# Where the first rotation tables stand in the sync queue of a state-space layer

**Trace summary.** The page is one execution under the profiler, slowest core; times in us unless marked ns, Lnnn a source line. Parts: engine busy times, 40 slices in busy tenths (PEclk is TensorE's granted clock), DMA queues, the critical chain, the costliest instruction groups (busy, mean ns, idle before and its releaser), DMA issues. The chain is left out here.

```text
span 1830.8 us, 26254 instructions; the slowest of 8 cores (1815.2 to 1830.8 us)
## 1 busy us (share of the span) xinstructions
PE 1626.4 (89%) x11282; PEld 1502.5 (82%) x11282; DVE 713.3 (39%) x1247; ACT 422.8 (23%) x648; POOL 497.7 (27%) x336
## 2 busy tenths in 40 slices
PE   4657777869999899999999999999989999777997
PEld 2334554669998799999999999999979999466997
DVE  5667777812114652323232323231374111473102
ACT  2213232332114522121212121212152000151100
POOL 3723113012332443333333333323432121320000
PEclk9978888979999899999999999999999999798998
DMA  8378778650110111111111111111111021427970
GB/s 226 102 211 249 236 235 265 201 163 25 47 47 24 47 47 47 47 47 47 47 47 47 48 46 52 43 59 50 41 47 47 30 78 58 119 93 231 294 280 13
DMA packets 139750, 186.66 MB, mean 102 GB/s; under 512 B 6129, under 2 KB 96593, under 8 KB 139636
## 3 DMA queue, kind: packets, MB, share of 16 engines
q1 hardware_dynamic: 121108, 170.98, 30.2%
q10 hardware_dynamic: 16496, 7.87, 1.8%
q0 software_dynamic: 2032, 6.13, 1.1%
HBM read 170.64 MB, written 1.72 MB: 94 GB/s over the span
## 5 line engine op out<-in xcount | busy, mean ns | idle before, releaser
L1096 PE MATMUL ps<-hhi,first_whi 128*128 128x344 f32 x1344 | 436.3, 325 | 11.9 <-DVE first_wlo L1081 8.3
L1097 PE MATMUL ps<-hhi,first_wlo 128*128 128x344 f32 x1344 | 431.5, 321 | 0.0
L1098 PE MATMUL ps<-hlo,first_whi 128*128 128x344 f32 x1344 | 431.4, 321 | 0.0
L1096 PEld LDWEIGHTS ps<-hhi,first_whi 128*128 128x128 f32 x1344 | 255.1, 190 | 14.5 <-DVE first_wlo L1081 8.6
L1097 PEld LDWEIGHTS ps<-hhi,first_wlo 128*128 128x128 f32 x1344 | 254.7, 190 | 1.2 <-issue 0.7
L1098 PEld LDWEIGHTS ps<-hlo,first_whi 128*128 128x128 f32 x1344 | 254.7, 190 | 0.0
L1096 PE MATMUL ps<-kk,first_whi 128*128 128x344 f32 x768 | 247.1, 322 | 1.7 <-POOL first_wlo L1081 1.1
L1098 PE MATMUL ps<-kk,first_whi 128*128 128x344 f32 x768 | 245.5, 320 | 0.0
L1097 PE MATMUL ps<-kk,first_wlo 128*128 128x344 f32 x768 | 244.4, 318 | 0.0
L1081 POOL TENSOR_TENSOR first_wlo<-first_wraw,first_whi 128x2048 fp32r<-128x2048 f32 x26 | 120.2, 4624 | 255.8 <-ACT first_whi L1075 255.8
L1559 DVE SCALAR_TENSOR_TENSOR pair<-ps,pair 128x344 f32<-128x344 f32 x96 | 49.6, 517 | 292.3 <-ACT pair L1466 290.9
(11 more groups left out here) (438 smaller groups left out, 2276.1 us busy)
## 6 DMA issues: line engine op xcount, KB each, us to landing
ring<-w_ada_in SPq DMA_DIRECT2D x43, 1024.0 KB, 8.5
e_raw<-mlp_w_in SPq DMA_DIRECT2D x32, 1024.0 KB, 16.2
wraw<-mlp_w_in SPq DMA_DIRECT2D x16, 1024.0 KB, 5.5
first_wraw<-mlp_w_in SPq DMA_DIRECT2D x16, 1024.0 KB
r_rot<-both SPq DMA_DIRECT2D x32, 256.0 KB, 3.9
ring<-w_ada_kv_in SPq DMA_DIRECT2D x8, 1024.0 KB, 8.9
first_wraw<-w_kv_in SPq DMA_DIRECT2D x6, 1024.0 KB
wada<-w_ada_in SPq DMA_DIRECT2D x5, 1024.0 KB, 15.6
```

The costliest lines, as they stand in the source:

```text
L1096: pe.matmul(out, lhs[0], rhs[0], start=first, stop=False)
L1097: pe.matmul(out, lhs[1], rhs[0], start=False, stop=False)
L1098: return pe.matmul(out, lhs[0], rhs[1], start=False, stop=last)
```

**Old kernel.**

| What | us |
|---|---|
| Median of 3 runs | 1833.25 (1829.35 to 1834.38) |
| The profiled execution | 1832.57, span 1830.8 on its slowest core |
| First operation of the state-space block | 77.8 |
| First tables complete on GpSimd | 96.3 |
| First scan begins on VectorE | 107.7 |
| Busy, 105 to 120 us | PE 7.94, DVE 11.99, ACT 2.71, POOL 7.22 |
| Busy, 150 to 200 us | PE 38.70, DVE 38.23, ACT 16.91, POOL 7.98 |
| Share of the transfer engines, 96 to 105, 105 to 120, 150 to 200 us | 1.05, 0.24, 0.82 |

**Reference program.**

```python
def _ssm_mixer(u, h0_re, h0_im, lam_re, lam_im, log_dt, b_re, b_im, c_re, c_im, d_skip, w_glu_a, w_glu_b):
    ...
    bu_r = jnp.einsum('btgh,gph->btgp', uf, bbr)
    bu_i = jnp.einsum('btgh,gph->btgp', uf, bbi)
    ...
    # per group of 16 channels: 64 complex states, s[t] = a * s[t-1] + bu[t]
    _, _, sr, si = lax.associative_scan(_ssm_combine, (a_r, a_i, xr, xi))
    ...
    y = (jnp.einsum('btgp,ghp->btgh', sr, c_re.astype(f32))
         - jnp.einsum('btgp,ghp->btgh', si, c_im.astype(f32))
         + d_skip.astype(f32).reshape(SSM_GROUPS, SSM_GROUP) * uf)
    g = jax.nn.gelu(y)
    out = (g @ w_glu_a) * jax.nn.sigmoid(g @ w_glu_b)

def _trunk(x, c, h0_re, h0_im, attend, p):
    sc = jax.nn.silu(c)
    for layer in range(DEPTH):
        mod = (sc @ p['w_ada'][layer] + p['b_ada'][layer]).reshape(nb, 1, N_MOD, D_MODEL)
        ...
```

**Change tried.** The two first table spreads are issued ahead of the first three weight loads of the block. All later steps of the queue keep their order.

```diff
             for n in range(HALVES):
+                if n == 0:
+                    spread_tables(0)
+                    spread_tables(1)
                 for k in range(PER):
                     if ADAS + PER * n + k < ADA_SLOTS:
                         load_ada(ADAS + PER * n + k)
-                if n == 0:
-                    spread_tables(0)
-                    spread_tables(1)
                 if n + 2 < HALVES:
                     spread_tables(n + 2)
```

**Effect.** New time over old: 0.9975, so close to no change.

| | before | after |
|---|---|---|
| Median, us | 1832.34 | 1828.40 |
| Ratio after / before, 95% interval | | 0.9975 (0.9967 to 0.9984) |
| The profiled execution, us | 1832.57 | 1824.70 |

The median of before is that of more runs than the three shown above. The change takes 0.25% off by the ratio, some 4.6 us (3.9 by the medians): small but clear of the noise.

The account below looks back on a forecast made before the run. The prediction took a chain as the bound: table to VectorE's scan, scan to TensorE's next states and, through the sync queue's order, the next weight loads. 7 us minus about 1.5 gave some 5.5: 1827.7 us, range 1823 to 1833.

Parts of the forecast that it names:

- Tables ahead, scan earlier: Start of the state-space part: with the spreads issued first, the first table lands at 100 to 101 and VectorE's scan starts about 7 us earlier.
- The second `states` stay where they are: TensorE's second group: modulation matmuls wait for weights until about 105 and 108, state matmuls start at 109 to 110, about as before.
- Scan, tables, loads and VectorE's operand all pay: After the first scan: scan, next tables, next weight loads and VectorE's operand for TensorE all come 6 to 7 us earlier.
- Less 1 or 2 us on the way to the end: From there to the kernel's end: the shift carries through the chain between engines, less 1 or 2 us.
- The slower side: Late loads land at 112 or more, second state matmuls start 3 to 5 us late: 1836 us; chance of slower 0.06.
- The ring: In the slower case, the ring runs behind from the late second state matmuls on, giving 1836 us.

**Why the prediction was right, and which of its terms were not.**

The prediction was 1827.7 us, range 1823 to 1833, with faster by over 0.3% and no more than 0.3% about equally likely. The kernel took 1828.40 us, 0.25% less than before (ratio 0.9975, 0.9967 to 0.9984). The forecast named the path that pays, an earlier scan that lets the sync queue go on to the next weight loads. Two terms of its sum and one of its reasons were off, and that the sum still came out near is in part luck. In what follows `states` are TensorE's state matmuls of a half, and moments are counted from the end of GpSimd's first tables, as means of 8 cores unless said otherwise.

**The main cause.** The gain is that the second set of three weight loads of the block leaves 4.5 us earlier. They stand in the sync queue behind the third table spread, which waits for the end of the first scan and for GpSimd's second tables; the early first tables brought both forward. The loads left at 24.1 us before and at 19.6 after, and the third `states` moved from 37.8 to 33.4. Two runs show it from both sides. With the old order of the tables, the first scan nearly as late as before (11.0 us, 11.4 before), and only these loads let past the third spread, the third `states` came at 33.0; the time was 5.1 us less than before, on a chip whose runs scatter by more than that. With the new order, the scan early at 6.5, and only these loads held until 23.0, the third `states` came at 35.9 and no gain could be measured: ratio 0.9994 (0.9978 to 1.0009). That interval still allows up to 0.22%, so a smaller part that the early scan pays by another way is not ruled out.

**Tables ahead, scan earlier: right, but over-sized.** The forecast had the first table landing 4 to 5 us after it was ready and the scan 7 us earlier. The scan moved by 4.8 us, from 11.4 to 6.6. The median of 3.9 us from issue to landing was read over the whole kernel; here four spreads leave together beside four small copies of ScalarE's queue. Which of these makes the first one late is not shown: with one table ahead and the weight loads right behind it, the scan started at 6.5 us all the same. The Trainium skill, DMA: Bandwidth & Descriptors, section "Queues, rings and completion order", says that each transfer engine consumes the descriptors of a ring in order. The trace agrees: the same spread, issued at once when the tables were ready, was used 11.4 us later behind the loads and 6.6 us later ahead of them.

**The second `states` stay where they are: wrong.** The forecast let the delayed weights land at about 105 and 108 us of the profile, and so the second `states` start 13 us after the tables, as before. They started 18.6 us after them, 5.6 later than before: on core 4 TensorE waited 12.44 us for the first of the delayed loads. Issuing the four spreads took 5.17 us on that core, not 2.5, and the loads left only then. This cost nothing, for a reason that the forecast did not have. With two of the three loads put back ahead of the tables, the second `states` came 10 us earlier and the third did not (33.9 us, 33.4 with the change): there the next loads, leaving at 19.7, held them. After the change two limits lie at about the same place: the late second `states`, by way of ScalarE's regrouping, for which TensorE waits 3.8 to 5.5 us, and the loads behind the scan.

**Scan, tables, loads and VectorE's operand all pay: one reason too many.** The forecast let the gain come through the next loads and through an operand from VectorE for which it had TensorE wait 3.7 us. In the third half that wait was 3.5 us on core 4 (the 3.7 was in the fourth), and it was not what ended last: in the kernel before, TensorE waited for weights after it, for 3.4 us. With the loads let past the third spread and the scan late, the operand was the last to hold the third `states`, at 33.0 us: that is where it would have allowed them before the change, 4.8 us ahead of the weights. It became worth something only when both other limits were lifted, with two of the first three loads ahead of the tables and the next three let past the third spread: the third `states` came at 29.5 and the kernel took 1824.89 us, ratio 0.9938 (0.9918 to 0.9958).

**Less 1 or 2 us on the way to the end: not seen.** The third `states` moved by 4.4 us, and the time by 3.9 to 4.6 (the difference of the medians, and 0.25% of the time). The two errors, 2.2 us too much at the scan and 1.5 us taken off for loss, cancelled for the most part: 5.5 us were forecast.

**The slower side.** It was to come if the late loads held the second `states` by 3 to 5 us. They held them by 5.6, and the kernel was faster all the same, since this half had slack that ran out only at the third. The ring did not run behind: in the rest of the block the waits for weights are 2.5 us in four pieces on core 4.

**What to carry to other kernels.**

In a queue that works in program order, ask of each wait not only what it guards but what stands behind it: here a table copy's wait for a scan and for GpSimd's tables held back weight loads that needed nothing from either, and that was the greater part of what the late table cost. A transfer put ahead of others may lose what they carry without harm, if the engine that waits for them is not the last; find the operation at which the paths meet again (here the third `states`) and compare moments counted from a common event, since single executions start a stage several microseconds apart. When two waits follow each other in front of one operation, shortening the first gains nothing while the second lasts: the operand wait of 3.5 us was hidden in this way by the weights that came 4.8 us later.

**What the runs showed of the hardware that was not expected.**

VectorE's scans and the products around them run up to 3.5 times slower while GpSimd works. The timeline of VectorE in the kernel with one table ahead, core 2, where GpSimd is idle in this stretch:

```profile
100.87 1.37 DVE L1011 TENSOR_TENSOR_SCAN r_xs<-pt,r_xm 128x128 f32<-128x128 f32 x4
102.27 0.69 DVE L1017 TENSOR_TENSOR r_before<-r_xs,r_rot 128x512 f32<-128x512 f32 x1
```

And in the changed kernel on core 4, where GpSimd makes its second tables from 101.75 on:

```profile
101.08 2.18 DVE L1010 TENSOR_TENSOR_SCAN r_xs<-pt,r_xm 128x128 f32<-128x128 f32 x4
103.29 1.36 DVE L1016 TENSOR_TENSOR r_before<-r_xs,r_rot 128x512 f32<-128x512 f32 x1
```

In the kernel before on core 4, with GpSimd's operations from 109.02 beside them:

```profile
110.66 4.76 DVE L1010 TENSOR_TENSOR_SCAN r_xs<-pt,r_xm 128x128 f32<-128x128 f32 x4
```

From its start to its end the whole first scan takes 11.6 us before, and 6.7 where GpSimd stands still. This is why a first scan that was made to wait for the first of the weight loads, and so started 2.4 us after that of before, still ended 1.9 us ahead of it. The Trainium skill, SBUF — State Buffer, section "SBUF: two separate sides", says that VectorE with two SBUF inputs and a GpSimd operation that reads SBUF lock one port pair against each other for a whole instruction. The trace fits this: `r_before` takes 0.69 us alone and 1.36 beside GpSimd, whose operations took 1.16 and 1.59 us there.

The table spreads, copies within the chip's own memory, also move more slowly than the weights. The rows give the changed kernel on core 4, for each stretch the busy time of PE, PEld, DVE, ACT and POOL, then the granted clock, the share of the transfer engines and GB/s:

```profile
92.00:101.00 9.00, 0.66 (x4) 0.42 (x4) 2.85 (x4) 1.98 (x5) 0.23 (x1) 0.73 0.83 173
101.00:115.00 14.00, 8.77 (x66) 4.85 (x66) 13.73 (x16) 0.74 (x2) 8.39 (x6) 0.69 0.84 255
```

In the first stretch mostly tables move, at 173 GB/s, in the second mostly weights, at 255, with nearly the same share of the engines busy. Narrower stretches of the same core part them further: from 93.5 to 97.4 us, before a weight load leaves, 181 GB/s at a share of 0.94, and from 104 to 109 us, after the tables have landed, 332 GB/s at 1.01. In the first, small copies of ScalarE's queue may still be under way beside the tables, and what they take of it is not shown.
